# Expert 0 of a routed layer: gather indices written by VectorE, ranks from summed choices, later splits and weight requests

**Trace summary.** One profiled execution on the slowest core, in us unless ns is written; L12 is line 12 of the kernel. 1 busy time (PEld: TensorE's weight loads), 2 busy tenths in 40 slices (PEclk: granted clock), 3 DMA queues, 4 the chain that ended last, 5 costly groups with the idle time before them and its releaser, 6 DMA issues.

```text
span 2554.2 us, 31372 instructions
## 1 busy us (share of the span) xinstructions
PE 2346.0 (92%) x11118; PEld 1855.7 (73%) x11118; DVE 1552.0 (61%) x1750; ACT 1223.7 (48%) x1398; POOL 299.2 (12%) x174
## 2 busy tenths in 40 slices
PE   8999999899999999999997599999999999999990
PEld 8888688567889998887886476666666666666660
DVE  4232576554336543226344588888888888888865
ACT  5111333453333432225232376776666766777651
POOL 0000000000000000000000112222222222223212
PEclk9999999999999999999998799999999999999995
DMA  5333133103325553332224499999999999999975
GB/s 195 94 95 99 42 99 99 50 26 143 113 91 156 174 182 123 99 99 87 75 82 165 146 392 399 411 403 403 397 397 397 411 402 396 395 410 404 402 301 219
DMA packets 136989, 579.26 MB, mean 227 GB/s; under 512 B 18088, under 2 KB 20320, under 8 KB 82400
## 3 DMA queue, kind: packets, MB, share of 16 engines
q1 hardware_dynamic: 131808, 561.67, 58.8%
q0 software_dynamic: 5120, 16.79, 2.1%
HBM read 570.01 MB, written 25.17 MB: 233 GB/s over the span
## 4 chain that ended last, share of the span: by engine, by line
PE 59%; DMA 19%; DVE 12%; issue 5%; ACT 4%; POOL 0%; DVEq 0%; SPq 0%; ACTq 0%; POOLq 0%
PE psd L725 36%; DMA e_raw<-in_w_gate_dram 10%; DMA e_raw<-in_w_down_dram 8%; DVE e_lo L2050 5%; PE psx L1114 3%; PE psx L1115 2%; ACT e_hi L1519 2%; PE psd L1142 2%; DVE y_sb L2173 1%; PE psd L1017 1%; PE psd L1018 1%; PE psd L1019 1%; PE psx L1033 1%; PE psx L1032 1%; PE psx L1034 1%
## 5 line engine op out<-in xcount | busy, mean ns | idle before, releaser
L2050 DVE TENSOR_TENSOR e_lo<-e_raw,e_hi 128x2048 fp32r<-128x2048 f32 x320 | 721.0, 2285 | 138.9 <-ACT e_hi L1519 137.5
L1519 ACT ACTIVATE e_hi<-e_raw 128x2048 fp32r<-128x2048 f32 x320 | 602.1, 1912 | 88.5 <-DMA e_raw<-in_w_gate_dram 65.9
L1629 DVE TENSOR_TENSOR w_lo<-w_raw,w_hi 128x1024 fp32r<-128x1024 f32 (+1 forms) x240 | 291.0, 1213 | 554.0 <-ACT w_hi L1192 553.8
L1192 ACT ACTIVATE w_hi<-w_raw 128x1024 fp32r<-128x1024 f32 (+1 forms) x240 | 252.0, 1050 | 681.2 <-PE psd L725 643.2
L1114 PE MATMUL psx<-e_hi,xt_pair 128*128 128x512 f32 x1024 | 430.5, 420 | 67.9 <-DVE e_lo L2050 62.3
L1115 PE MATMUL psx<-e_lo,xt_pair 128*128 128x512 f32 x1024 | 418.3, 408 | 0.0
L1114 PEld LDWEIGHTS psx<-e_hi,xt_pair 128*128 128x128 f32 x1024 | 204.3, 200 | 139.9 <-DVE e_lo L2050 91.8
L660 POOL DMA_INDIRECT y_rows<-y_sb,put_idx x32 | 208.0, 6500 | 592.9 <-DVE y_sb L2173 592.9
L1142 PE MATMUL psd<-e_raw,he 128*128 128x512 f32 x512 | 233.4, 599 | 3.4 <-DVE y_sb L2173 3.4
L1115 PEld LDWEIGHTS psx<-e_lo,xt_pair 128*128 128x128 f32 x1024 | 204.3, 199 | 41.8
L725 PE MATMUL psd<-act_hi,w_hi 128*128 128x512 f32 x576 | 224.2, 389 | 0.0
(11 more groups left out here) (327 smaller groups left out, 3259.6 us busy)
## 6 DMA issues: line engine op xcount, KB each, us to landing
e_raw<-in_w_gate_dram SPq DMA_DIRECT2D x128, 1024.0 KB, 11.2
e_raw<-in_w_up_dram SPq DMA_DIRECT2D x128, 1024.0 KB, 7.8
e_raw<-in_w_down_dram SPq DMA_DIRECT2D x128, 1024.0 KB, 10.1
w_raw<-in_w_in_dram SPq DMA_DIRECT2D x72, 512.0 KB, 3.6
w_raw<-in_w_ckv_dram SPq DMA_DIRECT2D x64, 512.0 KB, 3.7
w_raw<-in_w_out_dram SPq DMA_DIRECT2D x32, 512.0 KB, 3.6
w_raw<-in_w_cq_dram SPq DMA_DIRECT2D x32, 512.0 KB, 3.6
w_raw<-in_w_co_dram SPq DMA_DIRECT2D x32, 512.0 KB, 3.7
```

The lines of the kernel that those rows point to most:

```text
L1192: act.activation(w_hi[j % 2][:, :, 0:w], w_raw[j % 4][:, :, 0:w], ACT.Copy).then_inc(hi_done, 1)
L1519: act.activation(e_hi[n][:, :], raw_at(b, r)[:, :], ACT.Copy).then_inc(e_hi_done, 1)
L1629: dve.tensor_tensor(w_lo[j % 2][:, :, 0:w], w_raw[j % 4][:, :, 0:w], w_hi[j % 2][:, :, 0:w].bitcast(F32), ALU.subtract).then_inc(lo_done, 1)
L2050: dve.tensor_tensor(e_lo[n][:, :], raw_at(b, r)[:, :], e_hi[n][:, :].bitcast(F32), ALU.subtract).then_inc(e_lo_done, 1)
```

**Timings so far.**

- median of 3 runs: 2559.45 us (2553.6 to 2560.83)
- profiled execution: its own time, its span: 2556.15 us, 2554.2 us
- PE, DVE, ACT, POOL busy: 92%, 61%, 48%, 12%
- DMA, mean rate over the span: 227 GB/s
- DMA engines busy and rate, 1600 to 1700 us (experts): 1.01, 408 GB/s
- the same, 1440 to 1450 us (expert 0 begins): 0.10, 27 GB/s
- granted TensorE clock, 1400 to 1420 us; 1430 to 1440 us: 0.50; 0.69

**Computes.**

```python
g_sel = jnp.argmax(g_logits, axis=-1)
top_p, top_local = lax.top_k(jax.nn.softmax(e_logits, axis=-1), TOPK_IN_GROUP)
gates = p_g * top_p / top_p.sum(-1, keepdims=True)
expert_id = g_sel[:, None] * EXP_PER_GROUP + top_local
...
order = jnp.argsort(flat_e)
...
def expert_block(args):
    tok, e = args
    xb = x_pad[tok]
    a = jax.nn.silu(xb @ w_gate[e]) * (xb @ w_up[e])
    return a @ w_down[e]
```

**Patch.** The counts of ranks use running sums of the choices (`chose_sum`, made by VectorE), so 8 matmuls stand where 14 did. VectorE writes expert 0's column of indices (`take_idx`) straight from PSUM, ahead of the slot table, where GpSimd copied it from the table. VectorE's splits of pieces 1 and 2 stand behind the issue of the first gather, which GpSimd reports by raising `xg_zero` to 3, and so do the requests for pieces 6 and 7 (and 9, behind them in the queue). ScalarE makes the high parts of pieces 3 and 4 ahead of its share of the slot table.

```diff
-            for r in (5, 6, 7):
+            gate_up_piece(0, 5, 0)
+            sp.wait_ge(xg_zero, 3)
+            for r in (6, 7):
                 gate_up_piece(0, r, 0)
...
-            pool.wait_ge(slot_made, 2)
...
-                if not (isinstance(b, int) and b == 0):
+                if isinstance(b, int) and b == 0:
+                    pool.wait_ge(take_copied, 1)
+                else:
                     pool.wait_ge(xg_turned, b)
-                pool.tensor_copy(take_idx[:, 0:2], slots[0:BLOCK, col(b), 0:2].rearrange("s b c -> s (b c)")).then_inc(take_copied, 1)
-                wait_alone(pool, take_copied, b + 1, slot_made, 2)
+                    pool.tensor_copy(take_idx[:, 0:2],
+                                     slots[0:BLOCK, col(b), 0:2].rearrange("s b c -> s (b c)")).then_inc(take_copied, 1)
+                    wait_alone(pool, take_copied, b + 1, slot_made, 2)
...
             take(0)
+            pool.sem_inc(xg_zero, 1)
+            pool.wait_ge(slot_made, 2)
...
             for t in range(TT):
-                for s in range(t + 1):
-                    ins = pe.matmul(psx[0][:, NE * t:NE * t + NE], before[:, :] if s == t else ones_sq[:, :],
-                                    chose[:, s, :], start=(s == 0), stop=(s == t))
-            for s in range(TT):
-                ins = pe.matmul(psx[1][:, 0:NE], ones_sq[:, :], chose[:, s, :], start=(s == 0), stop=(s == TT - 1))
-            ins.then_inc(r_rank, 1)
+                o = psx[0][:, NE * t:NE * t + NE]
+                pe.matmul(o, before[:, :], chose[:, t, :], start=True, stop=(t == 0))
+                if t == 1:
+                    pe.matmul(o, ones_sq[:, :], chose[:, 0, :], start=False, stop=True)
+                elif t > 1:
+                    pe.wait_ge(r_chose, t)
+                    pe.matmul(o, ones_sq[:, :], chose_sum[:, t - 2, :], start=False, stop=True)
+            pe.wait_ge(r_chose, TT)
+            pe.matmul(psx[1][:, 0:NE], ones_sq[:, :], chose_sum[:, 2, :], start=True, stop=True).then_inc(r_rank, 1)
...
             for r in range(3):
                 e_split(0, r)
+            for r in range(2):
+                act.wait_ge(h_store[r], 16 * TT // 2)
+            for r in (3, 4):
+                e_split(0, r)
...
+            for s in range(TT - 1):
+                dve.wait_ge(r_chose, s + 1)
+                dve.tensor_tensor(chose_sum[:, s, :], chose_sum[:, s - 1, :] if s else chose[:, 0, :], chose[:, s + 1, :],
+                                  ALU.add).then_inc(r_chose, 1)
             e_split(0, 0)
...
-            e_split(0, 1)
             dve.wait_ge(slot_summed, 1)
             got = psx[0][0:BLOCK, 0:3 * NB].rearrange("s (b c) -> s b c", c=3)
+            dve.tensor_scalar(take_idx[:, 0:2], got[:, 0, 0:2], float(OUT_OF_RANGE), None, ALU.add).then_inc(take_copied, 1)
             dve.tensor_scalar(slots[0:BLOCK, :, 0:2], got[:, :, 0:2], float(OUT_OF_RANGE), None,
                               ALU.add).then_inc(slot_made, 1)
             dve.tensor_copy(slots[0:BLOCK, :, 2].bitcast(F32), got[:, :, 2]).then_inc(slot_made, 1)
+            dve.wait_ge(xg_zero, 3)
+            e_split(0, 1)
             e_split(0, 2)
```

More of the change, by code:

```diff
@@ L234, in layer @@
         chose = small("chose", [P, TT, NE])
+        chose_sum = small("chose_sum", [P, 3, NE])
         assert low[0] <= 136.0, low
@@ L1547, in gate_up @@
             def gate_up(b, more=False):
-                for r in range(3 if more or isinstance(b, int) and b == 0 else 4, 6):
+                for r in range(3 if more else 5 if isinstance(b, int) and b == 0 else 4, 6):
                     e_split(b, r, more)
```

**After the run.** The edit hardly moved the run time (-0.26%).

| | before | after |
|---|---|---|
| median | 2560.11 us (12 runs) | 2553.17 us (12 runs, 2548.56 to 2557.68) |
| ratio, 95% interval | | 0.9974 (0.9964 to 0.9984) |
| profiled execution's span | 2554.2 us | 2550.0 us |

The change made the kernel faster by 0.26%, about 6.7 us, with an interval of 4.1 to 9.2 us (the ratio's bounds times 2560 us). 0.26% is inside the bound of 0.3% that the forecast set between faster and the same, and the interval reaches across it.

A forecast was written before the change was run, and what follows sets the result against it. Behind the routing the weight stream (DMA at 408 GB/s) was taken as the bound, its start set by expert 0. Savings of about 2.7, 2.5 and 3.5 us sum to about 9 us, giving 2550.5 us, between 2545 and 2557 us.

The forecast's parts named there:

- A shift of the start is a shift of the end: Start of expert 0: bringing forward the next weight request, issued at 1450.51 us, should bring the end forward by as much.
- Ranks: Counts of ranks in the routing: six fewer matmuls at 0.475 us each save about 2.7 us, not hidden by VectorE's additions.
- Indices: Between slot table and first gather: GpSimd's 2.14 us copy falls away, dispatch of some 0.9 us stays; about 2.5 us saved.
- The gather: Expert 0's gather to the transposes: with requests behind the next split, about 5 us instead of 8.5, saving 3.5 us.
- the forecast's 9 us: Routing chain to the end: savings on ranks, indices and gather sum to about 9 us, 0.35%.
- The held requests do no harm: Pieces 6, 7 and 9: 3 MB, about 8 us at 408 GB/s, still fit before the stream's next request.
- The outcome that it held likeliest: Whole kernel: faster by over 0.3% at 0.53, against within 0.3% at 0.40 and slower at 0.07.

**Why the forecast was near, and which step of it failed.**

The main cause of the gain: the changed kernel begins the steady weight stream of the experts earlier, because the routing chain ahead of the first gather is 4.99 us shorter, and of this 4.66 us are left at the first weight request of expert 1. Six matmuls fewer in the counts of ranks gave 2.56 us of it, and the indices written by VectorE without GpSimd's copy 2.43 us. Measured from the choices, that request moved from 45.82 to 41.16 us, and the time moved by 6.7 us with an interval of 4.1 to 9.2 us.

- **A shift of the start is a shift of the end: right.** The forecast held that the weight stream is bound by DMA once it runs, and that it starts only when expert 0 is under way. With 40 more small matmuls ahead of the ranks, expert 1's first request came 17.55 us later than in the changed kernel, and the kernel took 2568.25 us, 15 us more than its 2553.17 us. By the two ratios the shift is about 12 to 20 us (an estimate from their intervals), so within the noise nothing made up for the late start. That DMA is the limit was not tried by itself: from 1600 to 1700 us the DMA engines are busy 1.01 in both kernels, but TensorE is busy 0.93 and 0.95 there too.
- **Ranks: right.** Six matmuls fewer were to save 2.7 us. At the 0.475 us each that the forecast gave, six make 2.85 us; in the chain of work of the kernel before the same four matmuls take 1.72 us, 0.43 us each, or 2.58 us for six. The copy of the ranks came 4.00 us after the choices instead of 6.56 us, so 2.56 us were saved. VectorE's three sums and the split of piece 0 ended before the ranks did: it still idled 0.83 us.
- **Indices: right.** 2.5 us were forecast, and the gather's start moved by 2.43 us beyond the ranks. The copy on GpSimd that fell away had taken 2.14 us where the same copy took 0.18 us for the next block; it ran beside a split on VectorE (1426.44 to 1428.71 us) and ended at 1428.75 us with it.
- **The gather: this step failed.** It was to land in about 5 us instead of 8.5 us, since the splits and requests are held until it is issued; that was 3.5 us of the forecast's 9 us. It took 8.83 us, so the term gave nothing; it took 0.33 us back, less than the 0.5 us by which two traces of the same code differed here. The hold opened too early. The increment behind the gather is carried out by GpSimd's instruction stream, and it released VectorE's split at 1426.40 us, 0.20 us before the gather's own start at 1426.60 us. The split then ran beside the gather's issue, which took 3.11 us instead of 1.14 us, and the request for piece 6 went out at 1428.76 us, before the issue ended at 1429.71 us. With the same signal given by a memset on GpSimd's engine behind the gather, the issue took 1.15 us, the rows arrived after 4.07 us, expert 1's first request came 4.88 us earlier than in the changed kernel, and the kernel took 0.9964 of the time before (0.9952 to 0.9976). With only the requests held until the rows had landed, the rows took 6.11 us. So of the 4.76 us lost against 4.07 us, about 2.7 us were the weight traffic and 2.0 us the overlap with the split, from one trace of each kernel.
- **What the forecast left out: an earlier gather meets the split that the copy had met.** In the kernel before GpSimd's copy ran beside VectorE's split of piece 2, and the gather came behind both. Without any hold, but with the new ranks and indices, the gather started as early as in the changed kernel, beside that split; its issue took 2.51 us instead of 1.14 us, and its rows came after 10.31 us instead of 8.50 us. So 1.8 us of the 4.99 us were lost again, 1.37 us of them in the issue; for the other 0.44 us no cause is shown. The kernel took 0.9992 of the time before (0.998 to 1.0003). The hold of the changed kernel, though it opened too early, kept 1.5 us of the 1.8 us by its trace; with the 40 more matmuls and the same hold the rows came after 9.32 us, which makes it 1.0 us.
- **The held requests do no harm: right.** In the kernel whose requests alone were held until the rows had landed they went out at 1436.27 us, and expert 1's first request followed at 1448.67 us, 12.29 us behind the start of the transposes as in the kernel before and in the changed one. From the choices it came 2.72 us earlier than in the changed kernel.

The sum of 9 us was 2.3 us above the measured 6.7 us; the trace's own sum, 4.66 us, lies 2.0 us below it, within the interval. That the forecast of 2550.5 us came near the measured 2553.17 us is in part luck: by the trace the chain gave 4.66 us, about half of the 9 us. The outcome that it held likeliest, faster by over 0.3%, did not come by the measured 0.26%. The difference between the traced 4.66 us and the timed 6.7 us is not explained; from expert 1's first request to the end the six profiled executions took 1100.2 to 1105.4 us (1103.7 before, 1102.3 after), so single traces do not settle it.

The Trainium skill has a rule for the early signal, on the page PSUM — Partial Sum Buffer, section "Engine vs sequencer instructions": an increment by the sequencer waits only until earlier instructions are dispatched, not until they are done, and a completion signal belongs on an engine instruction. Its example is on TensorE; the traces here agree for GpSimd: with the increment in the instruction stream the split was released 0.20 us before the gather's start, and with the increment on the engine's memset behind the gather it was released 1.36 us after that start.

**What to carry to other kernels.**

A hold is worth what its signal means: look in the trace at the time at which the held work starts, beside the start and the end of the work it should stay clear of, and at whether an engine or its instruction stream released it. When a chain ahead of a small transfer is shortened, ask which work the transfer now meets: here an earlier gather without a hold lost 1.8 us of its 5 us, most of it beside a split on VectorE that the removed copy had met before. A hold that opened only behind the gather's issue brought the first request forward by 9.5 us instead of 4.7 us. In a kernel that ends in a long stretch in which the DMA engines are busy throughout, the time at which the stretch's first waiting request goes out is the number to follow.

**What the runs showed of the hardware that was not expected.**

An indirect DMA's issue on GpSimd is slowed by a VectorE subtraction of two SBUF operands that runs beside it: 3.11 us in three kernels, and 2.51 us where it started later within the split, against 1.14 and 1.15 us without an overlap. In the kernel without a hold the split ended at 1433.63 us (1431.36 + 2.27) and the gather's issue at 1434.65 us (1432.14 + 2.51), 1.0 us later, about the time of a whole undisturbed issue. In the changed kernel the first of two splits (1426.40 us, 2.29 us long) ended at about 1428.7 us and the issue at 1429.71 us, again 1.0 us later, although the second split ran on beside it until 1430.90 us. The issue looks as if it waits for the end of the split that it met and then runs in full; that it waits rather than slows is read from these ends and was not tried by itself.

The Trainium skill, page SBUF — State Buffer, section "Who interferes with whom", says that a VectorE instruction with two SBUF inputs contends with a GpSimd instruction that reads SBUF, and that the one issued second blocks. The gather reads its indices from SBUF, and its 3.11 us agree: in the changed kernel the split had started 0.20 us before the gather.
